# First projection: quarter-wise splits, a wait for each operand, later transposes, constants on a second DMA queue

### What is the reference?

```python
def pool_layer(x, mem, mem_norm, norm_mix, w_in, ...):
    proj = rmsnorm(x, norm_mix) @ w_in            # x (256, 1024), w_in (1024, 1024)
    ...
    mk, mv = memory_kv(mem, mem_norm, w_mem_kv)   # rmsnorm(mem) @ w_mem_kv
    ...
```

### Which lines change?

The two small constants (identity and gamma rows) are issued from ScalarE's queue instead of SyncE's, where they stood between the left half of x and the first half of unit 0. Unit 1 of `w_in` is split in quarters like unit 0, on ScalarE and on VectorE. For both units a piece waits for its operands one by one (high tokens, high weights, low tokens, low weights) where it used to wait for the low weights first, which came last. The right half of x is transposed after all four pieces of unit 0 instead of after two; the pieces of units 0 and 1 use the left half alone. The order of ScalarE's and VectorE's work is otherwise the same.

```diff
--- before.py
+++ after.py
@@ -308,8 +308,6 @@
                              A["in"][0:P, :].rearrange("p (k n) -> p k n", k=2)[:, :, 512 * nb:512 * nb + 512])\
                     .then_inc(sem_, 16)
             x_half(0)
-            sp.dma_start(ident[:, :], A["ident"]).then_inc(s_cst, 16)
-            sp.dma_start(gamrow[0:NGROW, :], A["gamma_rows"]).then_inc(s_cst, 16)
             in_half(0, s_inl)
             in_half(1, s_raw[0])
 
@@ -397,6 +395,8 @@
         def _(act):
             A_ = nc.scalar.activation
             chain = [0]
+            act.dma_start(ident[:, :], A["ident"]).then_inc(s_cst, 16)
+            act.dma_start(gamrow[0:NGROW, :], A["gamma_rows"]).then_inc(s_cst, 16)
 
             def link(ins):
 
@@ -494,11 +494,13 @@
             k_x, k_m = SET["a_mix"], SET["mem"]
             to_a, to_m = [(GCOL["a_norm_mix"], a_hi)], [(GCOL["mem_norm"], m_hi)]
 
-            def part_hi(n):
-
-                if n % 2 == 0:
+            def part_hi(n, us=0):
+
+                if us:
+                    act.wait_ge(s_raw[1], 16)
+                elif n % 2 == 0:
                     act.wait_ge(*((s_raw[0], 16) if n else (s_inl, 16)))
-                v = slice(FIRST_PARTS[n], FIRST_PARTS[n] + 512)
+                v = slice(UNIT * us + FIRST_PARTS[n], UNIT * us + FIRST_PARTS[n] + 512)
                 A_(w_hi[:, v], raw[:, v], ACT.Copy).then_inc(s_hi if n == 3 else s_inh, 1)
             transposed_hi(k_x, to_a, (0,))
             part_hi(0)
@@ -506,7 +508,8 @@
             transposed_hi(k_x, to_a, (1,))
             part_hi(2)
             part_hi(3)
-            split_hi(U0["in"] + 1)
+            for n in range(4):
+                part_hi(n, 1)
             transposed_hi(k_x, to_a, (2, 3))
             split_hi(U0["in"] + 2)
             act.wait_ge(s_xl, 16)
@@ -987,10 +990,10 @@
             k_x, k_m = SET["a_mix"], SET["mem"]
             to_a, to_m = [(GCOL["a_norm_mix"], a_hi, a_lo)], [(GCOL["mem_norm"], m_hi, m_lo)]
 
-            def part_lo(n):
-
-                dve.wait_ge(*((s_hi, 1) if n == 3 else (s_inh, n + 1)))
-                v = slice(FIRST_PARTS[n], FIRST_PARTS[n] + 512)
+            def part_lo(n, us=0):
+
+                dve.wait_ge(*((s_hi, us + 1) if n == 3 else (s_inh, 3 * us + n + 1)))
+                v = slice(UNIT * us + FIRST_PARTS[n], UNIT * us + FIRST_PARTS[n] + 512)
                 V.tensor_tensor(w_lo[:, v], raw[:, v], w_hi[:, v].bitcast(fp32), ALU.subtract)\
                     .then_inc(s_lo if n == 3 else s_ino, 1)
             transposed_lo(k_x, to_a, (0,))
@@ -999,7 +1002,8 @@
             transposed_lo(k_x, to_a, (1,))
             part_lo(2)
             part_lo(3)
-            split_lo(U0["in"] + 1)
+            for n in range(4):
+                part_lo(n, 1)
             transposed_lo(k_x, to_a, (2, 3))
             split_lo(U0["in"] + 2)
             inverse_rms("a_mix").then_inc(s_rst, 1)
@@ -1587,20 +1591,32 @@
 
                 return mult_pieces(U0["in"] + j, [(2 * j + k, 2 * PAIR[G0["in"] + nb], 512, D * k + 512 * nb)], AH, 0, KC - 1,
                                    need=in_need)
-            for n in range(4):
-                pe.wait_ge(*((s_lo, 1) if n == 3 else (s_ino, n + 1)))
-                ins = in_piece(0, n // 2, n % 2)
-                if n == 3:
-                    ins.then_inc(s_mm, 1)
-                if n == 1:
-                    pe.wait_ge(s_x, 16)
-                    flips(lambda T: tok(x_sb, D, T), (2, 3))
-            pe.wait_ge(s_lo, 2)
-            in_piece(1, 0, 0)
-            in_piece(1, 0, 1)
-            in_piece(1, 1, 0)
+
+            def first_piece(us, n):
+
+                c, b = 2 * us + n % 2, 2 * PAIR[G0["in"] + n // 2]
+                cols = slice(FIRST_PARTS[n], FIRST_PARTS[n] + 512)
+                hi, lo = ring(w_hi, us)[:, cols], ring(w_lo, us)[:, cols]
+                pe.wait_ge(s_nhi, 4 * SET["a_mix"] + us + 1)
+                pe.wait_ge(*((s_hi, us + 1) if n == 3 else (s_inh, 3 * us + n + 1)))
+                for T in range(2):
+                    MM(bank(b + T), chT(a_hi, c, T), hi, start=c == 0, stop=False)
+                in_need(c)
+                for T in range(2):
+                    MM(bank(b + T), chT(a_lo, c, T), hi, start=False, stop=False)
+                pe.wait_ge(*((s_lo, us + 1) if n == 3 else (s_ino, 3 * us + n + 1)))
+                for T in range(2):
+                    ins = MM(bank(b + T), chT(a_hi, c, T), lo, start=False, stop=False)
+                return ins
+            for n in range(3):
+                first_piece(0, n)
+            first_piece(0, 3).then_inc(s_mm, 1)
+            pe.wait_ge(s_x, 16)
+            flips(lambda T: tok(x_sb, D, T), (2, 3))
+            for n in range(3):
+                first_piece(1, n)
             mem_flip(0)
-            in_piece(1, 1, 1).then_inc(s_mm, 1)
+            first_piece(1, 3).then_inc(s_mm, 1)
             pe.wait_ge(s_lo, 3)
             in_piece(2, 0, 0)
             in_piece(2, 0, 1)
```

### What did one profiled run look like?

One profiled execution on the slowest core, in us unless ns is written; L12 is line 12 of the kernel. 1 busy time (PEld: TensorE's weight loads), 2 busy tenths in 40 slices (PEclk: granted clock), 3 DMA queues, 4 the chain that ended last, 5 costly groups with the idle time before them and its releaser, 6 DMA issues.

```text
span 986.9 us, 12385 instructions
## 1 busy us (share of the span) xinstructions
PE 968.8 (98%) x4798; PEld 776.7 (79%) x4798; DVE 576.6 (58%) x851; ACT 494.9 (50%) x686; POOL 5.7 (1%) x13
## 2 busy tenths in 40 slices
PE   8999999999999999999999999999999999999996
PEld 6877888888878877788888888877778788888885
DVE  5554766555355455666655437588774675546434
ACT  6654644434344664644444337556675454445332
POOL 0000000000000000000000001000000000000000
PEclk9999999999999999999999999999999999999998
DMA  8715555555445420554555549433324455545551
GB/s 348 226 56 180 185 196 185 176 196 182 172 169 192 152 83 9 209 210 170 177 206 192 183 164 350 162 139 117 121 94 156 142 195 188 170 170 195 204 177 43
DMA packets 25924, 168.76 MB, mean 171 GB/s; under 512 B 2792, under 2 KB 3798, under 8 KB 6679
## 3 DMA queue, kind: packets, MB, share of 16 engines
q1 hardware_dynamic: 24647, 163.57, 46.6%
q0 software_dynamic: 1232, 4.57, 1.2%
HBM read 167.05 MB, written 1.08 MB: 170 GB/s over the span
## 4 chain that ended last, share of the span: by engine, by line
PE 92%; DVE 3%; ACT 2%; DMA 1%; issue 1%; SPq 0%; ACTq 0%; DVEq 0%
PE ps L1438 78%; PE ps L1554 1%; PE ps L2097 1%; PE ps L1771 1%; PE ps L2108 1%; DVE w_both L872 1%; DMA x_sb<-in_x 1%; PE ps L2127 1%; PE ps L2196 1%; PE ps L1834 1%; ACT w_both L412 1%; PE ps L1663 1%; PE ps L1654 1%; PE ps L1514 1%; PE ps L1626 1%
## 5 line engine op out<-in xcount | busy, mean ns | idle before, releaser
L872 DVE TENSOR_TENSOR w_both<-raw,w_both 128x2048 fp32r<-128x2048 f32 x150 | 342.1, 2286 | 205.9 <-ACT w_both L412 205.9
L1438 PE MATMUL ps<-w_both,a_hi 128*128 128x512 f32 (+1 forms) x1536 | 414.8, 392 | 3.6 <-DVE m_lo L910 1.9
L412 ACT ACTIVATE w_both<-raw 128x2048 fp32r<-128x2048 f32 x150 | 286.4, 1916 | 184.3 <-DMA raw<-in_down 43.6
L1438 PEld LDWEIGHTS ps<-w_both,a_hi 128*128 128x128 f32 x1536 | 281.1, 188 | 64.6 <-issue 10.5
L1438 PE MATMUL ps<-w_both,a_lo 128*128 128x512 f32 (+1 forms) x768 | 235.2, 387 | 0.0
L1438 PEld LDWEIGHTS ps<-w_both,a_lo 128*128 128x128 f32 x768 | 143.6, 188 | 30.3
L1438 PE MATMUL ps<-w_both,h_hi 128*128 128x512 f32 x576 | 158.4, 396 | 0.0
L1438 PEld LDWEIGHTS ps<-w_both,h_hi 128*128 128x128 f32 x576 | 107.5, 188 | 25.7
L1438 PE MATMUL ps<-w_both,h_lo 128*128 128x512 f32 x288 | 90.5, 395 | 0.0
L1438 PE MATMUL ps<-w_both,m_hi 128*128 128x512 f32 x256 | 71.4, 401 | 0.0
L587 ACT ACTIVATE mlp_a<-ps,tiny 128x256 f32<-128x256 f32 x44 | 18.5, 471 | 98.5 <-PE ps L1438 98.5
(11 more groups left out here) (241 smaller groups left out, 686.6 us busy)
## 6 DMA issues: line engine op xcount, KB each, us to landing
raw<-in_a_gu SPq DMA_DIRECT2D x22, 1024.0 KB, 4.8
raw<-in_b_gu SPq DMA_DIRECT2D x22, 1024.0 KB, 4.8
raw<-in_up SPq DMA_DIRECT2D x16, 1024.0 KB, 4.8
raw<-in_down SPq DMA_DIRECT2D x16, 1024.0 KB, 4.8
raw<-in_a_down SPq DMA_DIRECT2D x11, 1024.0 KB, 4.8
raw<-in_b_down SPq DMA_DIRECT2D x11, 1024.0 KB, 4.8
raw<-in_front SPq DMA_DIRECT2D x8, 1024.0 KB, 4.9
raw<-in_gates SPq DMA_DIRECT2D x8, 1024.0 KB, 4.8
```

The costliest lines, as they stand in the source:

```text
L412: A_(ring(w_hi, us)[:, 0:n], ring(raw, us)[:, 0:n], ACT.Copy).then_inc(s_hi, 1)
L872: V.tensor_tensor(ring(w_lo, us)[:, 0:n], ring(raw, us)[:, 0:n], ring(w_hi, us)[:, 0:n].bitcast(fp32), ALU.subtract).then_inc(s_lo, 1)
L1438: ins = MM(ps[:, b + T, 0:wd], chT(parts[ap_], c, T), wp[wp_][:, off:off + wd], start=(c == first and pn == 0), stop=(c == last and pn == 2))
```

### How fast was the old version?

| | |
|---|---|
| time, median of 3 (range) | 988.96 us (988.57 to 989.46) |
| the profiled execution: time, span | 988.66 us, 986.9 us |
| busy share of the span: PE, DVE, ACT | 98%, 58%, 50% |
| granted TensorE clock, mean of the span | 0.997 |
| HBM read | 167.05 MB, 170 GB/s over the span |
| DMA from 16 us to 22 us | 426 GB/s |
| TensorE not busy from 0 us to 46 us | 2.83 us (43.17 us busy) |

### What was predicted before the run?

The prediction took TensorE, busy for 98% of the span, as the bound. Waits of 0.4 + 0.8 = 1.2 us removed plus 0.3 us made 1.5 us off, giving 987.4 us, with a range of 986.5 to 988.5 us.

### Faster or slower?

New time over old: 0.9985, so close to no change.

The changed kernel takes 987.71 us (median; 986.86 to 988.37), beside 989.12 us (988.57 to 990.28) for the kernel before: 1.41 us less, ratio 0.9985 with a 95% interval of 0.9979 to 0.9990. That is less than the 0.2% that the forecast calls faster.

The account below looks back on a forecast made before the run.

Parts of the forecast that it names:

- The waits for the right half of x and for the first low quarter go, 1.2 us by the profile.: At the kernel's start, TensorE's waits of 0.8 us for x and 0.4 us before the first piece both go.
- Four pieces last from about 8.6 to 14 us, past the landing of the right half of x at 12.8 us.: Ahead of the right half's transposes, 24 matmuls instead of 12, at 0.228 us each, last 5.5 us and cover its DMA.
- 0.3 us more from the modelled ends of matmuls and from constants that land sooner.: At the start, an estimated extra gain: by starts of matmuls the gap before x's transposes is 1.1 us; constants land sooner.
- The right tokens' high parts start 0.7 us later, and TensorE may wait 0.1 to 0.3 us for unit 3's low half.: Losses after the start: high parts slip from 13.56 us; unit 3's low half, ended at 26.25 us, is wanted 1.5 us sooner.
- The zeros keep TensorE until 8.66 us.: Before the first piece, zeros occupy TensorE until 8.66 us, while the high quarter it needs is ready at about 8.1 us.
- Nothing behind it has slack to add or lose.: After the start, the work is the same and no slack changes the gain, so the sum is 1.5 us off.
- The way in which the prediction saw it end slower: Constants compete with x's left half, first transposes slip, units 2 and 3 come late: about 990 us; chance of slower 0.04.

### Why was the prediction right, and where its sum was not?

The forecast was 1.5 us less, inside 0.2%; 1.41 us was measured (987.71 against 989.12 us). The main cause is the one it named: two standstills of TensorE in the first 13 us, for the right half of x and for the first low quarter of the weights, are gone. From the matmuls of zeros ahead of the first piece to the third transposes of the memory tokens TensorE took 21.66 us before and 20.11 us after, 1.55 us less. A second cause, which the prediction did not name, adds 0.36 us at the end of the kernel. Between the two places all eleven traces of these kernels took 943.96 to 944.19 us.

- **"The waits for the right half of x and for the first low quarter go, 1.2 us by the profile."** Right, and by starts of matmuls it is the 1.55 us. With the right half of x transposed after four pieces instead of two, and nothing else changed, the kernel before took 0.66 us less over these matmuls; with that alone undone in the changed kernel it took 1.43 us more, and TensorE stood 1.34 us for the DMA of x again. With the low weights waited for first again, it took 0.63 us more. The medians of whole executions show less: 0.48 us gained by these later transposes alone, with an interval that reaches zero, 0.5 us lost with them undone and 0.14 us lost with the low weights first. The traces show which waits went, and the medians don't settle how much each is worth on average.
- **"Four pieces last from about 8.6 to 14 us, past the landing of the right half of x at 12.8 us."** Right in every trace with the later transposes, but with less room than it seemed. The right half landed anywhere from 12.6 to 14.05 us, and the first piece started as early as 8.07 us (in the trace with the later transposes undone); 24 matmuls of 0.228 us from there would end at about 13.5 us. So by this estimate some executions of the changed kernel may still wait up to 0.5 us. No trace caught one.
- **"0.3 us more from the modelled ends of matmuls and from constants that land sooner."** The first half holds, the second does not. With the constants on the second queue alone the kernel took 989.80 us against 989.54. The right half of x, issued 1 us sooner, did not land sooner: 12.6 to 14.05 us in eight traces, against 12.8, 13.1 and 14.0 us in the three in which it was issued at 4.24 us. With only this part undone the changed kernel was 1.28 us faster than before, within its interval of the 1.65 us with it. The DMA engines were full (410 GB/s from 9 to 12.8 us in the changed kernel), and the constants, landed by 5.4 us, waited for TensorE's zeros.
- **"The right tokens' high parts start 0.7 us later, and TensorE may wait 0.1 to 0.3 us for unit 3's low half."** The wait is right. TensorE's weight load stood 0.33 us at 26.89 us, which cost its matmuls 0.17 us (3.38 us against 3.21 us from the second to the third transposes of the memory tokens). The high parts started at 16.14 us instead of 13.56 us, 2.58 us later, of which 1.51 us is the later start of the second zeros in that trace.
- **"The zeros keep TensorE until 8.66 us."** That was one execution. The first zeros start at 1.62 or 1.63 us each time, at 0.86 us apiece on the lower clock (1.2 GHz) and 0.43 us on the higher (2.4 GHz), and in ten traces the clock rose anywhere from 4.67 to 7.80 us (11.03 us in one with fewer zeros). The second zeros then start between 6.75 and 8.29 us. Before, such a delay ran into the wait for the right half of x, whose landing does not depend on the zeros; after, TensorE has no wait left to take it up, so it reaches the end. This is argued from the rows, not run by itself. It fits the profiled pair, where a clock 3.06 us later cost 1.51 us, nearly all of the 1.55 us won. It also fits the spread of the times: the middle half of the 22 executions lies within 0.47 us before and within 1.01 us after, and on another chip within 0.28 us before and 0.54 us after. The Trainium skill ("TensorE: Matmul & The Clock Gate", Part 1: The HAM clock gate) says that the gate runs freely and isn't reset when a kernel starts, and that the rise varies by 500 ns either way for it. That it varies agrees; but here it varied over 3.1 us.
- **"Nothing behind it has slack to add or lose."** Wrong, and this is the step that failed. VectorE's first add of the last stage started 0.86 us after its matmul in all five traces of kernels in which unit 1 of the weights is split whole, by one instruction on each engine, and 0.50 us in all six in which it is split in quarters. The wait itself was over at the same point, 0.44 us behind the matmul, in all eleven; VectorE then took 0.42 us to its next instruction in the five and 0.07 us in the six. The last store ended 3.02 us after its issue in all six with quarters and in the two with unit 1 whole and the constants on SyncE's queue. In the three with unit 1 whole and the constants issued by ScalarE it took 3.75, 3.87 and 4.02 us, and these three had a load of instructions between issue and end. With unit 1 whole and all else as changed the kernel took 988.77 us against 987.51 on the same chip, 1.26 us more, of which 0.36 and 0.85 us lie in these two places and 0.02 us where unit 1 is used. The quarters themselves gain nothing there: what they do is add three instructions each to ScalarE and VectorE.

That the added instructions shift where the loads of instructions fall is the reading that fits, but no run moved instructions without changing the work, so the mechanism is not shown. The Trainium skill ("Runtime: NRT & Kernel Launch", Instruction fetch mechanics) says that each engine loads its instructions in blocks by a DMA queue of its own while it executes, and that a crossing is mostly hidden. The traces show such loads, of 8 and 16 KB, and they do move: near the end, one of 8 KB began 0.7 to 1.0 us after the start of that add in the five traces with the delay, and 3.9 us or more after it in the six without. It began behind the delay, not ahead of it, so it isn't seen to cause it. Inside the last store, such a load goes with 0.7 to 1.0 us that are not hidden.

Put together: 1.55 us less at the start and 0.36 us less at the end would be 1.9 us. The lowest times differ by 1.71 us (988.57 and 986.86) and the medians by 1.41; the half microsecond between is put down to late clocks by subtraction, and was not measured. So the sum came out near its forecast by some luck, with two wrong terms that offset each other: an end that was not foreseen, and a clock that was taken as fixed. The way in which the prediction saw it end slower, by late first transposes and late units 2 and 3, did not come: the left half of x did land later (5.05 against 4.55 us), but behind the zeros.

### What carries over to other kernels?

When a wait for a load is removed at the start of a kernel, ask what it was hiding: here TensorE ran unbroken from its first matmul afterwards, and the times spread twice as wide as before. Before a part of a change is credited with a gain of half a microsecond, undo it alone and compare the traces stretch by stretch to the end; here the part that the times credited most (the quarters of unit 1) made a difference of 0.02 us where it acted. And look at the DMA engines before issuing a load sooner: here they moved 410 GB/s, and a load issued 1 us sooner landed no sooner.

### What did the runs show of the hardware that was not expected?

- TensorE's clock rose at 4.67 to 7.80 us in ten traces with the same matmuls from 1.62 us on, and at 11.03 us in the one where a gap of 1.7 us stood between the first zeros and the transpose of the constants.
- The same add on VectorE started 0.36 us later behind its matmul in each kernel with three instructions less on VectorE and on ScalarE, though its wait was over at the same point.
- A last store of 0.5 MB took 3.02 us from issue to the end of the span in eight of eleven traces, and 3.75 to 4.02 us in the three that had an instruction load inside it.
